# Three projection panels of a transformer kernel are computed between the units of two attention stages

### What is the reference?

```python
def memory_attention(q_mem, mem, mem_norm_g, w_mem_kv):
    kv = rms_norm(mem, mem_norm_g) @ w_mem_kv          # 256x1024 @ 1024x512
    k, v = jnp.split(kv, 2, axis=-1)
    ...                                                # softmax attention, 4 heads of 64

def diff_attention_mixer(h, mem, w_in, ...):           # uses the first memory projection
    proj = h @ w_in                                    # q, k, v, qm
    ...                                                # 6 heads, two maps each: p0 - lam * p1
    return jnp.concatenate([o, om], axis=-1) @ w_out
# the second mixer (hgrn2_mixer), much later, uses the second memory projection

def moba_layer(x, pos, w_in, w_out):
    h = x @ w_in                                       # 256x1024 @ 1024x4096
    q, k, v, g = _split(h, ODD_SPLITS)
    ...                                                # rope, 16 heads of 64, causal
    return (_merge(o) * jax.nn.silu(g)) @ w_out
```

### What does the change do?

The second memory projection leaves `mem_kv` and becomes a job of its own, computed inside differential attention (12 heads' maps and 4 memory heads, 16 units). The two gate panels leave `in_odd` and are computed inside block attention (16 units). The new class `Aside` cuts each panel into four blocks, two for each half, and puts each behind the scores of one unit: units 1, 4, 7, 10 in differential attention, units 0, 1, 3, 4, 6, 7, 9, 10 in block attention. The weights' rounding and the rest are done by ScalarE and VectorE inside the attention stage, the result is evicted from a bank pair that the third score bank and the identity turns used; so these stages have two score banks and no 18 identity turns at the start. The first eight heads of block attention are copied out by ScalarE without their gate, and one multiplication gates them together later. The scales of `x` in `mem_kv` are computed one or two steps earlier.

```diff
         self.split_last = (0, 0)
         self.at = 0
-    def add(self, runs):
+    def add(self, runs, aside=False):
         self.jobs.append(runs)
         self.starts.append(len(self.flat))
         for r in runs:
             r.first, r.group, r.halves, r.pairs = len(self.flat), self.groups, self.halves, self.pairs
-            r.elsewhere = self.elsewhere
+            r.elsewhere, r.aside, r.asides = self.elsewhere, aside, self.asides
             if r.kind == "routed":
                 self.elsewhere += r.count // SLOTS
             r.split_before = self.split_last
             if r.parts:
                 self.split_last = (r.parts, len(self.flat) + r.count - 1)
...
         m.uses = i * (per // SLOTS) + (r.first + j) // SLOTS
         m.landed = 32 * (m.uses + 1 - r.elsewhere)
         group = r.group + j // r.acc
-        m.bank, m.before = group % SLOTS, i + group // SLOTS
+        m.bank, m.before = (SLOTS, r.asides + j) if r.aside else (group % SLOTS, i + group // SLOTS)
         m.halves = i * (per * r.parts) + (r.halves + j * r.parts)
         m.pairs = i * (per * (r.parts == 2)) + (r.pairs + j * (r.parts == 2))
         m.buffer = (r.halves + j * r.parts) % 2
...
         src = r.source(m.p)
         nk, width = r.part_shape(m.j)
         for h in range(max(r.parts, 1)):
+            if only and h != only[0]:
+                continue
             kind = r.kinds[h]
             if r.split:
                 pe.wait_ge(k.lo_ready, m.halves + (h + 1))
             else:
                 passes = ((k.ring[:, m.slot, 0:nk * width].rearrange("p (k c) -> p k c", k=nk), src),)
             for o in range(width // P if kind == "F" else r.tiles):
+                if only and o != only[1]:
+                    continue
                 if r.kind == "R":
                     out = k.ps[:, 2 * m.bank, 0:S]
                 elif kind == "F":
...
                 if r.bias is not None and closes and kind == "T":
                     row = r.bias(m.p) if r.kind == "FT" else r.bias(m.p)[:, at:at + width]
                     last = nc.tensor.matmul(out, k.ones_row[0:1, 0:P], row, start=False, stop=True)
-            if h == 0 and r.parts == 2:
+            if h == 0 and r.parts == 2 and (not only or only == (0, 1)):
                 last.then_inc(k.first_half_used, 1)
-        last.then_inc(k.panel_used, 1)
+        if not only or only == (1, 1):
+            last.then_inc(k.panel_used, 1)
+    def evict(self, eng, m, which):
+        k, r = self.k, m.r
+        if r.on == which and m.j % r.acc == r.acc - 1:
+            eng.wait_ge(k.panel_used, m.number + 1)
+            q = m.p if r.acc == 1 else m.j // r.acc
+            r.evict(k.nc, k.ps[:, 2 * m.bank:2 * m.bank + 2, :], q).then_inc(k.group_read[m.bank], 1)
     def stage(self, name, side=None, extra=(), source=(), features=None, norm=False, heads=None,
               first_turns=0, last_turns=0, spare="six"):
...
     squares, first_half, roots, scales = scales_of(k, st)
     junk = lambda t: k.ps[:, 6 + t, :]
-    return {"act": {2: [lambda: squares(0, k.x, junk), lambda: squares(1, k.x, junk)], 3: [roots]},
-            "dve": {2: [first_half], 3: [scales]}}
+    return {"act": {1: [lambda: squares(0, k.x, junk), lambda: squares(1, k.x, junk), roots]},
+            "dve": {1: [first_half, scales]}}
 def router_rows(rows):
...
+class Aside:
+    def __init__(self, stream, slots, late=0, late_parts=None):
+        self.stream, self.slots, self.late, self.late_parts = stream, slots, late, late_parts
+        self.panels = [(r, p) for r in stream.jobs[stream.at] for p in range(r.count)]
+        self.blocks = [(q, h, o) for q in range(len(self.panels)) for h in range(2) for o in range(2)]
+        assert len(slots) == len(self.blocks) and all(r.parts == 2 for r, _ in self.panels)
+    def place(self, q):
+        r, p = self.panels[q]
+        return self.stream.place(r, 0, p)
+    def all_read(self, eng):
+        m = self.place(len(self.panels) - 1)
+        eng.wait_ge(self.stream.k.group_read[m.bank], m.before + 1)
+    def first_read(self, eng):
+        m = self.place(0)
+        eng.wait_ge(self.stream.k.group_read[m.bank], m.before + 1)
+    def products(self, pe, s):
+        for (q, h, o), at in zip(self.blocks, self.slots):
+            if at == s:
+                self.stream.products(pe, self.place(q), only=(h, o))
+    def prepare(self, s, split):
+        for j in range(2, 2 * len(self.panels) + 1):
+            if self.slots[2 * (j - 2) + 1] != s:
+                continue
+            if j < 2 * len(self.panels):
+                split(self.place(j // 2), (j % 2,))
+            else:
+                self.stream.first_of_next(split)
+    def evict(self, eng, s, which):
+        for q in range(len(self.panels)):
+            if self.slots[4 * q + 3] + 1 == s:
+                self.stream.evict(eng, self.place(q), which)
 def unit(scores, values, scale=1.0, mask=None, causal=False, n=S, factor=None, floor=False):
...
     exps = k.xn.rearrange("p t (c n) -> p (t c) n", n=2 * S)
     exps_t = work[:, 0:4, :].rearrange("p (b s) n -> p b (s n)", b=2)
     diagonals = work[:, 4:6, :].rearrange("p b (t n) -> p b t n", t=TT)
-    score_banks = (0, 1, 6)
+    score_banks = (0, 1) if aside else (0, 1, 6)
+    held = len(score_banks)
+    late = aside.late if aside else 0
+    def out_of(g):
+        _, r0, dv, _, _ = groups[g]
+        return k.ps[r0:r0 + dv, 4 + g % 2, 0:S]
+    def gated(g):
+        return groups[g][4] is not None and g >= late
     with stage(k, name) as st:
         scores_ready, neg_max_ready, exp_done = st.sem("scores_ready"), st.sem("neg_max_ready"), st.sem("exp_done")
         norms_ready, transposed, pt_ready = st.sem("norms_ready"), st.sem("transposed"), st.sem("pt_ready")
         values_done, out_read, dve_order = st.sem("values_done"), st.sem("out_read"), st.sem("dve_order")
+        out_copied = st.sem("out_copied") if late else None
         def scores_of(s):
-            return k.ps[:, score_banks[s % 3], :]
+            return k.ps[:, score_banks[s % held], :]
+        if aside:
+            @st.block.sync
+            def _(sp):
+                k.stream.ahead(sp)
         @st.block.tensor
         def _(pe):
             for s in range(n_units + 3):
                 if s < n_units:
                     u = units[s][0]
-                    if s >= 3:
-                        pe.wait_ge(exp_done, s - 2)
+                    if s >= held:
+                        pe.wait_ge(exp_done, s - held + 1)
                     for t, at, n in u.tiles:
                         for i, (q, key) in enumerate(u.scores):
                             last = nc.tensor.matmul(scores_of(s)[:, at:at + n], q[:, t * P:(t + 1) * P], key[:, 0:n],
                                                     start=(i == 0), stop=(i == len(u.scores) - 1))
                     last.then_inc(scores_ready, 1)
+                if aside:
+                    aside.products(pe, s)
                 if 2 <= s <= n_units + 1:
                     m = s - 2
                     u = units[m][0]
-                    if m == 0:
+                    if m == 0 and not aside:
                         turn_identity(k, 18, 7)
                     pe.wait_ge(norms_ready, m + 1)
                     if m >= 2:
                     _, r0, dv, _, _ = groups[g]
                     pe.wait_ge(pt_ready, m + 1)
                     if first and g >= 2:
-                        pe.wait_ge(out_read, g - 1)
+                        if g - 2 < late:
+                            pe.wait_ge(out_copied, g - 1)
+                        else:
+                            pe.wait_ge(out_read, g - 1 - late)
                     for b, rows, first_token, to in u.blocks:
-                        last = nc.tensor.matmul(k.ps[r0:r0 + dv, 4 + g % 2, first_token:S], u.values(b),
+                        last = nc.tensor.matmul(out_of(g)[:, first_token:S], u.values(b),
                                                 exps_t[0:rows, m % 2, to:to + S - first_token],
                                                 start=(first and b == 0),
                                                 stop=(is_last and b == u.blocks[-1][0]))
                     last.then_inc(values_done, 1)
-            turn_identity(k, last_turns, 7)
+            turn_identity(k, last_turns, 0 if aside else 7)
         @st.block.vector
         def _(dve):
             o = Order(dve, dve_order)
+            def split(m, halves=(0, 1)):
+                k.stream.rest_of_weights(dve, m, halves)
             def masked_max(s):
                 u = units[s][0]
...
             def outputs(m):
                 u, g, _, is_last = units[m]
-                if is_last and groups[g][4] is not None:
-                    _, r0, dv, dst, gate = groups[g]
+                if is_last and gated(g):
+                    _, _, _, dst, gate = groups[g]
                     dve.wait_ge(values_done, m + 1)
```

(59 more changed lines are left out.)

### What does the profiler show before the change?

How to read it: one execution, slowest core, us unless ns; L and a number is a source line. 1 busy time by engine, 2 the same in 40 slices (tenths; PEclk the granted TensorE clock), 3 DMA queues, 4 the chain that set the end, 5 groups by cost and what they waited for, 6 DMA issues and landing times. The chain is left out here.

```text
span 3122.5 us, 43115 instructions
## 1 busy us (share of the span) xinstructions
PE 3014.5 (97%) x17959; PEld 2637.2 (84%) x17959; DVE 2007.9 (64%) x2237; ACT 1512.8 (48%) x1692; POOL 24.1 (1%) x41
## 2 busy tenths in 40 slices
PE   7999998899999999999999999999999999999998
PEld 6889897788888899778888888998789798997898
DVE  4547647555455467498898987554555756787755
ACT  4543343334344345477777776443434445432453
POOL 0001000000000000000000000000000000000000
PEclk9999999999999999999999999999999999999999
DMA  5338650065555567599999998541445143345142
GB/s 194 132 124 265 223 185 28 9 242 189 188 189 184 173 211 243 201 361 351 354 363 350 370 349 298 174 145 60 141 167 177 42 162 135 135 152 177 55 169 95
DMA packets 197852, 606.10 MB, mean 194 GB/s; under 512 B 19648, under 2 KB 59401, under 8 KB 154394
## 3 DMA queue, kind: packets, MB, share of 16 engines
q1 hardware_dynamic: 192306, 588.23, 53.0%
q0 software_dynamic: 3872, 12.71, 1.3%
q10 hardware_dynamic: 1480, 2.41, 0.3%
HBM read 602.26 MB, written 1.05 MB: 193 GB/s over the span
## 5 line engine op out<-in xcount | busy, mean ns | idle before, releaser
L2121 DVE TENSOR_TENSOR w_lo<-ring,w_hi 128x2048 fp32r<-128x2048 f32 x336 | 769.7, 2292 | 336.2 <-ACT w_hi L2016 331.0
L2016 ACT ACTIVATE w_hi<-ring 128x2048 fp32r<-128x2048 f32 x336 | 643.1, 1915 | 367.4 <-PE ps L1963 153.4
L358 DVE TENSOR_TENSOR w_lo<-ring,w_hi 128x2048 fp32r<-128x2048 f32 (+2 forms) x209 | 469.4, 2247 | 480.1 <-ACT w_hi L349 479.4
L349 ACT ACTIVATE w_hi<-ring 128x2048 fp32r<-128x2048 f32 (+2 forms) x209 | 392.7, 1881 | 645.1 <-PE ps L470 488.4
L470 PE MATMUL ps<-h_hi,w_hi 128*128 128x256 f32 x1616 | 463.7, 287 | 17.6 <-DVE w_lo L358 10.7
L470 PE MATMUL ps<-h_lo,w_hi 128*128 128x256 f32 x1616 | 459.7, 284 | 0.0
L470 PE MATMUL ps<-h_hi,w_lo 128*128 128x256 f32 x1616 | 459.5, 284 | 0.0
L470 PEld LDWEIGHTS ps<-h_hi,w_hi 128*128 128x128 f32 x1616 | 312.5, 193 | 22.2 <-issue 17.0
L470 PEld LDWEIGHTS ps<-h_lo,w_hi 128*128 128x128 f32 x1616 | 312.6, 193 | 0.3
L470 PEld LDWEIGHTS ps<-h_hi,w_lo 128*128 128x128 f32 x1616 | 312.6, 193 | 0.0
L1926 PE MATMUL ps<-w_hi,h_hi 128*128 128x512 f32 x672 | 266.6, 397 | 1.4 <-DVE w_lo L2121 1.4
(11 more groups left out here) (539 smaller groups left out, 5544.3 us busy)
## 6 DMA issues: line engine op xcount, KB each, us to landing
ring<-in_moe_w_gate_up SPq DMA_DIRECT2D x224, 1024.0 KB, 4.9
ring<-in_moe_w_down SPq DMA_DIRECT2D x112, 1024.0 KB, 4.9
ring<-in_w_in SPq DMA_DIRECT2D x58, 1024.0 KB, 6.9
ring<-in_w_in_even SPq DMA_DIRECT2D x30, 1024.0 KB, 6.9
ring<-in_dense_w_gate_up SPq DMA_DIRECT2D x22, 1024.0 KB, 7.7
ring<-in_w_in_odd SPq DMA_DIRECT2D x16, 1024.0 KB, 6.7
arena<-in_w_ada POOLq DMA_DIRECT2D x24, 512.0 KB, 4.9
ring<-in_b_w_in SPq DMA_DIRECT2D x12, 1024.0 KB, 6.2
```

The source lines that it names most:

```text
L349: k.nc.scalar.activation(self.part(k.w_hi, b, m), src, ACT.Copy).then_inc(k.hi_ready, 1)
L358: k.nc.vector.tensor_tensor(self.part(k.w_lo, b, m), src, self.part(k.w_hi, b, m).bitcast(F32), ALU.subtract).then_inc(k.lo_ready, 1)
L2016: nc.scalar.activation(high(g, h), raw(g, h), ACT.Copy).then_inc(k.hi_ready, 1)
L2121: nc.vector.tensor_tensor(low(g, h), raw(g, h), high(g, h).bitcast(F32), ALU.subtract).then_inc(k.lo_ready, 1)
```

### How long did it take before?

| what | value |
|---|---|
| time, median of 3 | 3129.0 us (3126.4 to 3129.66) |
| span of the profiled execution, first to last instruction | 3122.5 us |
| its mean granted TensorE clock | 0.989 |
| busy TensorE / VectorE / ScalarE | 3014.5 / 2007.9 / 1512.8 us |
| one rounding of half a panel (ScalarE, L349) | 1.88 us on average |

### Did it help?

New time over old: 1.0082, so slower.

The changed kernel takes 3150.8 us (3147.2 to 3153.2) against 3127.7 us before in the same comparison (3122.5 to 3129.7): the ratio is 1.0082, with a 95% interval of 1.0067 to 1.0097. It is 23 us slower; no change was forecast.

A forecast was written before the change was run, and what follows sets the result against it. TensorE was taken as the limit inside block attention. Gains of 2.3 and 1 us against two stalls of 2.5 us made 1.7 us slower as counted; with stalls partly meeting existing waits, 3128 us, no change, range 3118 to 3137.

The forecast's parts named there:

- TensorE is the limit in block attention, so the blocks add their own time and hide little: Block attention: TensorE busy 19.88 of 20 us, so a projection block of about 2.9 us mostly adds its own time.
- The Silu eviction stalls once, 2.5 us, near the end of block attention: Near block attention's end: eviction with a 1.28 us table load each way, about 2.5 us of stall with no block left.
- the sum: Whole kernel: -2.3 - 1 + 2.5 + 2.5, 1.7 us slower as counted; likeliest no change, as some stalls meet existing waits.
- A stall costs its own length: Both attention stages: stalls entered as about 2.5 us each, with no term for TensorE's clock.
- The identity turns are only filler whose 2.18 us can be had, and two score banks cost nothing while TensorE is the limit: Attention stages: 18 turns fill a 2.18 us starting wait that blocks can use; two score banks instead of three cost nothing.
- The first transposes of block attention come 3.5 us later, so that two blocks gain 2.3 us: Block attention's start: rounding and split delay first transposes 3.5 us; two blocks (5.8 us) stand there, gaining 2.3 us.
- The weight split in the middle of differential attention costs 2.5 us: Middle of differential attention: the split for the next stage costs about 2.5 us.
- The first boundary gains 1 us by earlier scales: First boundary: diagonals (0.48 us) and roots move ahead of it, gaining about 1 us.

### Why was the prediction wrong?

The main cause: the moved panels brought their side work, rounding by ScalarE, the split by VectorE and the eviction by ScalarE, into the program order of engines that already carry the attention's maxima and exponentials there. TensorE then waits behind this work, and four of the five falls of its clock to half come in waits of TensorE inside these stages or within 2 us behind them; the fifth follows the 1.5 us at the start of block attention that the kernel before has too, without a fall. Moving the eviction one unit earlier took the kernel from 3150.8 to 3140.3 us; cutting the rounding and the split to a sixteenth as well (the moved products then use weights that are not prepared) took it to 3126.4 us, level with the 3127.0 us before the change, with all the moved products still inside the attention stages. By the medians that is about 10 us for the place of the eviction and 14 us for the weight work; by the ratios to the kernel before (1.0082, 1.0057, 0.9996) it is 8 and 19 us.

- *TensorE is the limit in block attention, so the blocks add their own time and hide little.* Right in direction. With the earlier eviction, at full clock throughout, block attention took 68.6 us against 41.4 before: 27.3 us more for 23 us of products.
- *The Silu eviction stalls once, 2.5 us, near the end of block attention.* This step failed. I looked at the second eviction only, and its stall was 2.69 us, as expected. Both panels share one pair of banks, so the second panel's first block waits for the first eviction, and this wait of 6.27 us was not in the sum: ScalarE first stood still for 3.36 us until a maximum that came behind a weight split, then did its exponentials and copies, loaded the table of Silu (1.28 us) and evicted (1.02 us).
- *A stall costs its own length.* This step failed too: the clock was put at nothing in the sum. Before, both stages ran at a granted clock of 1.00; after, at 0.91 over 60.0 us and 0.89 over 80.3 us. The missing share is about 5 and 9 us of full-speed time, as much as the 5.0 and 9.9 us of idle time that TensorE gained; it is the most that the clock can have cost, since a part of it fell into the idle time. The block behind the 6.27 us took 4.9 us, most of it at 1.2 GHz, instead of 3.1 us at 2.4 GHz. The Trainium skill, in TensorE: Matmul & The Clock Gate, Part 1, says that the throttled state is the default and that activity releases it. The runs agree in that in these two stages the clock fell in or shortly behind idle time and that full clock came back within a projection block in four of five cases.
- *The identity turns are only filler whose 2.18 us can be had, and two score banks cost nothing while TensorE is the limit.* Not borne out: without the turns and with two banks, but nothing moved, the kernel took 3175.2 us, and TensorE stayed at half clock for most of two stages while it was busy 20.00 of 20 us. The rule just named, read as "any busy time brings full clock", is not borne out there. In the changed kernel the second bank shows as a wait of 2.35 us at the start of differential attention, for a bank that an exponential behind the weight split still held; with a sixteenth of the weight work it is gone. How much of the 23 us the turns and the third bank would have saved is not shown: with turns put back in differential attention the clock fell there all the same.
- *The first transposes of block attention come 3.5 us later, so that two blocks gain 2.3 us.* They came 10.1 us after the stage's start instead of 3.8, so 6.3 us later for two blocks of 3.1 us each at full clock: no gain. The first maximum's mask started 4.1 us into the stage instead of 0.9, behind the rounding and split, and the first block ran mostly at half clock. In differential attention, where no gain was forecast, they came 3.2 us later for one block of 3.1 us: right.
- *The weight split in the middle of differential attention costs 2.5 us.* Nearly right in size, too short in sum: the wait was 3.0 us, and the clock fell behind it. With rounding and split cut to a sixteenth the stage took 50.0 instead of 60.5 us.
- *The first boundary gains 1 us by earlier scales.* From the first product to differential attention the kernel took 14.3 us less for one panel of about 11.5, so nearly 3 us were gained, more than counted.

On the Silu eviction's cost, the Trainium skill, in ScalarE: Activation LUTs, What ACT_TABLE_LOAD costs, gives for every switch about 1.28 us for the load and about 1.38 us more for a drain. Here the load took 1.28 us, began 0.01 us after the copy ahead of it ended (2428.61 against 2428.60 us) and was followed by the eviction 0.02 us after its own end (2429.91 against 2429.89), so no time for a drain shows.

What stays open: whether the third bank or the turns hold the clock in the kernel without blocks, what either would be worth in the changed kernel, and how the 14 to 19 us of the weight work divide between waits and clock.

### What carries over to other kernels?

Before work is put into the gaps of a pipelined stage, follow all that comes with it, not only the matmuls: each preparation and eviction takes a place in its engine's program order, and everything of the host stage that stands behind it there moves too. Put an eviction where its engine waits anyway, and look for the buffer it frees: with one buffer, the next block cannot start before it. Before filler that keeps TensorE busy and a spare score bank are given up, price the stage at half clock: without both, stages of 41 us took 62 and 64.

### What was not expected of the hardware?

Once TensorE's clock had fallen at the start of a stage with two score banks and no turns, f32 scores, transposes and values alone did not bring it back for nearly all the rest of stages of 62 and 64 us (busy 20.00 of 20 us at a clock of 0.50). The same kinds of work did bring it back in the changed kernel, 18 us behind its last projection block:

```profile
2466.00:2472.00 6.00, 6.00 (x18) 3.54 (x18) 4.27 (x16) 2.59 (x10) 0.00 (x0) 0.50 0.00 0
2472.00:2474.00 2.00, 2.00 (x10) 1.21 (x10) 0.88 (x3) 0.84 (x2) 0.00 (x0) 0.87 0.00 0
```

What makes the difference is not shown. The same untouched latent attention took 32.6 us in some executions, at a clock of 1.00, and 37 to 39 us in others, with its clock at half for a part of it; a difference of 6 us between two profiles of this kernel can be that alone.
